# A hybrid streaming block on eight cores: squares before keys and values, earlier row loads, a shorter series

## The edit

It has three parts.

1. DVE forms the sum of squares before `xg_near`; PE turns the squares straight behind tile 1, does two of the eight key/value blocks, spreads the reciprocal, and then does the other six.
2. `decay_rates` is merged: each step of the series is one instruction (add a constant, multiply by z) in place of two, 18 steps in place of 27 for parts 1 and 2. Part 1 stands ahead of the wait for `inv_rms`, part 2 behind `conv(0)`.
3. `bias_rows` lies in `after_lower` and is loaded ahead of the last `o_attn` slab, once tile 6 is done; `gain_rows` is loaded ahead of `o_lru` slab 0, once tile 7 is done. `o_lru` slab 0 goes to `rows_early`, and `out` slab 0 to the ring. The keys still wait for `gated`.

```diff
-EARLY = [("o_attn", 7)] + [("o_lru", i) for i in range(8)] + [("out", 0)]
+EARLY = [("o_attn", 7)] + [("o_lru", i) for i in range(8)]
...
-        gain_rows, bias_rows = rows_wide[0:2, 1, 0:N_LATE], x_wide[0:2, 0:N_HALVES - N_LATE]
+        gain_rows, bias_rows = rows_wide[0:2, 1, 0:N_LATE], after_lower[0:2].rearrange("p a k t -> p (a k t)")[:, 0:N_HALVES - N_LATE]
...
-        early = ([rows_wide[:, 0, :], after_lower[:].rearrange("p a k t -> p (a k t)")]
-                 + [rows_early[:, g, :] for g in range(EARLY_SLOTS)])
+        early = [rows_wide[:, 0, :]] + [rows_early[:, g, :] for g in range(EARLY_SLOTS)]
...
-                    sp.wait_ge(lru_done, KB)
-                    sp.dma_start(gain_rows, lates.rearrange("(h t) n -> h t n", h=2)[:, 0, :])\
-                        .then_inc(halves_loaded, 16)
                     sp.wait_ge(gated, KB)
-                    sp.dma_start(bias_rows, late_halves).then_inc(halves_loaded, 16)
                     sp.dma_start(keys[:], sub_keys).then_inc(keys_loaded, 16)
                 if key in EARLY:
 
-                    sp.wait_ge(lru_done, KB - 1 if EARLY.index(key) < 2 else KB)
+                    sp.wait_ge(lru_done, KB - 1 if EARLY.index(key) == 0 else KB)
+                    if EARLY.index(key) == 0:
+                        sp.dma_start(bias_rows, late_halves).then_inc(halves_loaded, 16)
+                    elif EARLY.index(key) == 1:
+                        sp.dma_start(gain_rows, lates.rearrange("(h t) n -> h t n", h=2)[:, 0, :])\
+                            .then_inc(halves_loaded, 16)
...
-                def horner(ns):
+                def series(ns):
                     for n in ns:
-                        chain(v.tensor_tensor(poly, poly, z, ALU.mult))
-                        chain(v.tensor_scalar(poly, poly, 1.0 / (2 * n + 1), None, ALU.add))
+                        chain(v.scalar_tensor_tensor(out=poly, in0=poly, scalar=1.0 / (2 * n + 1), in1=z,
+                                                     op0=ALU.add, op1=ALU.mult))
...
-            v.tensor_tensor(xg_near[:], ib[:, :, T - NEAR:T],
-                            cols("g_mix", KB).unsqueeze(2).to_broadcast([P, KB, NEAR]), ALU.mult)\
-                .then_inc(near_ready, 1)
...
             ins.then_inc(ss_ready, 1)
+            v.tensor_tensor(xg_near[:], ib[:, :, T - NEAR:T],
+                            cols("g_mix", KB).unsqueeze(2).to_broadcast([P, KB, NEAR]), ALU.mult)\
+                .then_inc(near_ready, 1)
...
+            decay_rates(1)
             dve.wait_ge(inv_rms_ready, 1)
...
                 if m == 0:
-                    decay_rates(1)
+                    decay_rates(2)
                 if m == 1:
-                    decay_rates(2)
```

More of the change, by code:

```diff
@@ L648, in decay_rates @@
                     chain(v.tensor_tensor(z, s_, s_, ALU.mult))
-                    chain(v.tensor_scalar(poly, z, 1.0 / (2 * terms + 1), 1.0 / (2 * terms - 1),
-                                          ALU.mult, ALU.add))
-                    horner(range(terms - 2, 3, -1))
-                else:
-                    horner((3, 2, 1, 0))
-                    chain(v.tensor_tensor(poly, poly, s_, ALU.mult))
-                    chain(v.tensor_scalar(poly, poly, 2.0, None, ALU.mult))
+                    chain(v.tensor_scalar(poly, z, 1.0 / (2 * terms + 1), None, ALU.mult))
+                    series(range(terms - 1, 4, -1))
+                else:
+                    series(range(4, 0, -1))
+                    chain(v.scalar_tensor_tensor(out=poly, in0=poly, scalar=1.0, in1=s_, op0=ALU.add, op1=ALU.mult))
                     chain(v.tensor_scalar(z, L, 0.0, None, ALU.min))
-                    chain(v.tensor_tensor(z, z, poly, ALU.subtract))
+                    chain(v.scalar_tensor_tensor(out=z, in0=poly, scalar=-2.0, in1=z, op0=ALU.mult, op1=ALU.add))
                     do(v.tensor_scalar(lam[:, 6, :], z, -LRU_C, None, ALU.mult))
@@ L1126, in _ @@
             lru_tile(1)
-            pe.wait_ge(near_ready, 1)
-            kv_slabs(first_half)
             pe.wait_ge(ss_ready, 1)
@@ L1136, in _ @@
             last.then_inc(sum_ready, 1)
-            kv_slabs(second_half)
+            pe.wait_ge(near_ready, 1)
+            kv_slabs(range(2))
             pe.wait_ge(mat_loaded, 16)
@@ L1144, in _ @@
             last.then_inc(spread_rms, 1)
+            kv_slabs(range(2, KB))
             folded("q", own, first_half)
```

## What the kernel has to compute

```python
xn = rmsnorm(h, norm_mix_g)
lru_x, lru_g, q, k, v, g_lru, g_attn = split(xn @ w_in + b_in)
y_lru = rglru_branch(lru_x, lru_g, ...)          # conv of 4, gates, a scan over time
y_attn = sliding_window_attention(rope(rmsnorm(q)), rope(rmsnorm(k)), v, sinks)
h = h + (sigmoid(g_lru) * (y_lru @ w_o_lru) + sigmoid(g_attn) * (y_attn @ w_o_attn)) @ w_out
hn = rmsnorm(h, norm_ffn_g)
q = hn @ w_q + b_q                               # 8 heads x 2 halves of 128
# top 16 of 128 keys per half, top 16 of the 256 sums, softmax -> gates, experts
h = h + sum over the 16 experts of each head: gate * gelu(hn . u[expert]) * v[expert]
# in rglru_branch:
log_a = LRU_C * r * log_sigmoid(lru_L)           # the decay
```

## Where the time went without the edit

| what | us |
|---|---|
| median of 3 runs (405.25 to 406.4) | 405.89 |
| the profiled execution, device time | 405.57 |
| its span, core 6, the slowest | 403.8 |
| spans of cores 0 to 7 | 398.1, 395.9, 403.2, 401.6, 401.8, 399.2, 403.8, 398.3 |
| PE, DVE, POOL, ACT busy on core 6 | 262.8, 246.0, 180.7, 88.8 |

### Profiler output for the unedited kernel

One profiled execution on the slowest core, in us unless ns is written; L12 is line 12 of the kernel. 1 busy time (PEld: TensorE's weight loads), 2 busy tenths in 40 slices (PEclk: granted clock), 3 DMA queues, 4 the chain that ended last, 5 costly groups with the idle time before them and its releaser, 6 DMA issues.

```text
span 403.8 us, 3633 instructions; the slowest of 8 cores (395.9 to 403.8 us)
## 1 busy us (share of the span) xinstructions
PE 262.8 (65%) x1240; PEld 123.2 (31%) x1240; DVE 246.0 (61%) x499; ACT 88.8 (22%) x143; POOL 180.7 (45%) x154
## 2 busy tenths in 40 slices
PE   5899987799998669995816363460722615409086
PEld 1475553463662135675602020110100101002031
DVE  0973999999999942273579925849046073270640
ACT  2803231166495621041141100110000000000000
POOL 2631170404312200006567675758656566574870
PEclk9599999989999858887665757575685975957669
DMA  6999999965959999816999999999999999999994
GB/s 142 341 329 338 348 316 326 340 227 164 287 161 303 332 333 338 260 64 155 311 325 317 305 314 322 323 330 312 299 330 309 330 307 314 342 304 332 284 339 181
DMA packets 32859, 117.45 MB, mean 291 GB/s; under 512 B 3652, under 2 KB 3908, under 8 KB 32584
## 3 DMA queue, kind: packets, MB, share of 16 engines
q0 software_dynamic: 18432, 67.12, 51.1%
q1 hardware_dynamic: 14408, 50.10, 38.5%
HBM read 116.94 MB, written 0.26 MB: 290 GB/s over the span
## 4 chain that ended last, share of the span: by engine, by line
DMA 25%; PE 24%; DVE 23%; issue 20%; POOL 6%; ACT 2%; SPq 0%; POOLq 0%; DVEq 0%; ACTq 0%
PE bank L1277 5%; DMA ring<-v_emb,expert 5%; PE bank L1216 5%; DVE xc L709 4%; DMA rows_early<-v_emb,expert 4%; DMA ring<-u_emb,expert 4%; DMA x_wide<-late_halves 4%; PE bank L1320 3%; POOL rows_in L457 2%; DMA rows_in<-v_emb,expert 2%; DVE rows_in L999 2%; DMA rows_early<-u_emb,expert 2%; DMA rows_in<-u_emb,expert 2%; DMA ib<-x_t 2%; POOL ring L457 2%
## 5 line engine op out<-in xcount | busy, mean ns | idle before, releaser
L1320 PE MATMUL bank<-ring,w_sel 128*64 128x512 f32 x100 | 32.3, 784 | 40.6 <-DMA ring<-v_emb,expert 30.7
L999 DVE CUSTOM_DVE_ANT_0 ring<-ring,x_wide 128x1024 f32<-128x1024 f32 x26 | 31.8, 1225 | 41.7 <-DMA ring<-u_emb,expert 41.0
L408 POOL TENSOR_TENSOR w_lo<-ring,w_hi 128x1024 fp32r<-128x1024 f32 x8 | 21.7, 2715 | 70.0 <-ACT w_hi L474 66.1
L457 POOL DMA_INDIRECT rows_in<-u_emb,expert x21 | 22.0, 1047 | 59.0 <-DVE expert L976 49.0
L1320 PE MATMUL bank<-rows_in,w_sel 128*64 128x512 f32 x76 | 24.0, 761 | 26.0 <-DVE w_sel L1013 22.2
L1320 PE MATMUL bank<-rows_early,w_sel 128*64 128x512 f32 x64 | 19.7, 748 | 29.3 <-DVE w_sel L1013 27.3
L999 DVE CUSTOM_DVE_ANT_0 rows_in<-rows_in,x_wide 128x1024 f32<-128x1024 f32 x21 | 25.2, 1223 | 19.1 <-DMA rows_in<-u_emb,expert 18.9
L596 ACT ACTIVATE acts<-dots 128x8 f32<-128x8 f32 x8 | 1.7, 209 | 155.0 <-DVEq L1002 132.1
L457 POOL DMA_INDIRECT ring<-u_emb,expert x26 | 26.5, 1021 | 16.4 <-issue 5.9
L457 POOL DMA_INDIRECT ring<-v_emb,expert x25 | 28.8, 1151 | 11.0 <-issue 8.9
L1104 PE MATMUL bank<-ring,xg_near 128*64 128x512 f32 x128 | 29.2, 598 | 1.6 <-DVE kv L740 1.6
(11 more groups left out here) (241 smaller groups left out, 501.1 us busy)
## 6 DMA issues: line engine op xcount, KB each, us to landing
ring<-slabs SPq DMA_DIRECT2D x74, 512.0 KB, 17.4
rows_early<-slabs SPq DMA_DIRECT2D x8, 512.0 KB, 9.6
ib<-x_t SPq DMA_DIRECT2D x8, 256.0 KB, 8.6
row<-rows SPq DMA_DIRECT2D x1, 1344.0 KB, 22.7
keys<-sub_keys SPq DMA_DIRECT2D x1, 1024.0 KB, 17.0
gw<-gates_w SPq DMA_DIRECT2D x1, 512.0 KB, 17.9
rows_wide<-slabs SPq DMA_DIRECT2D x1, 512.0 KB, 5.9
after_lower<-slabs SPq DMA_DIRECT2D x1, 512.0 KB, 6.8
```

Source lines behind the costliest of these rows:

```text
L408: pool.tensor_tensor(w_lo[:, m % 2, :], place(("lru", m)), w_hi[:, m % 2, :].bitcast(F32), ALU.subtract).then_inc(w_lo_ready, 1)
L457: pool.indirect_dma_start(rows_of(i), None, (u_emb, v_emb)[table], bass.IndirectOffsetOnAxis(expert[:, r, GROUPS * h2 + g:GROUPS * h2 + g ...
L999: v.tensor_tensor_reduce(slot, slot, x_wide[:], 1.0, 0.0, ALU.mult, ALU.add, dots[:, batch % 2, g:g + 1]).then_inc(dot_done, 1)
L1320: last = mm(bank[OUT_BANK][OWN * h:OWN * (h + 1), :], w_sel[:, batch % 2, g, :], rows_of(i)[:, HALF * h:HALF * (h + 1)], start=(batch == 0 ...
```

## Timing with the edit

Faster: a run takes 3.4% less time than it did.

| | before | after |
|---|---|---|
| median, us | 405.58 (4 runs, 405.25 to 406.40) | 393.15 (4 runs, 392.45 to 406.37) |
| ratio, with its 95% interval | 1 | 0.966 (0.963 to 0.970) |
| profiled execution: time, span, slowest core | 405.57, 403.8, core 6 | 392.45, 390.6, core 5 |

The changed kernel is faster by 12.4 us. The forecast was 391.6, the range 388.5 to 397.5. A run in which the cores of one die took longer at a lower clock, as in the one of 406.37 (cores 2 and 3 took 402 to 405 us at a mean clock of 0.71 to 0.72, the others under 390), counts in the medians and ranges of this document but not in its ratios.

A forecast was written before the change was run, and what follows sets the result against it. PE and DVE hand the path to each other until the gathers, which are bound by DMA bytes. Parts 1 and 2 give 7.5 us, part 3 6.7, counted as 14.0: 405.57 - 14.0 = 391.6 us, range 388.5 to 397.5.

The forecast's parts named there:

- Part 1: At the squares: PE meets them at 28.0, DVE's first convolution starts at 32.5 for 37.79, 5.2 us earlier; `xg_near` costs nothing.
- Part 2: In the decay series: 18 steps of 0.205 us leave DVE's path, 3.7 us.
- the hole: DVE's wait for `inv_rms`: the first nine series steps, 1.85 us, fit there from 30.1 to 32.0 and cost nothing.
- POOL's locks: DVE steps blocked by POOL: such waits are inherited by the next DVE instruction; none of the long step's 2.1 us saved.
- What arrives: Up to the scores: the smaller of DVE's 8.9 us and PE's waits of 6.5, plus 1.0 of clock: 7.5 (6.5 to 8.5).
- Slabs: Weight slabs in the DMA queue: lru tile has 4 us of cover, out and query slabs some 7; they cost nothing.
- Part 3: Row loads before the output product: PE's 7.6 us wait goes, y is late next, first out slab at 143.9; 6.7 us.
- The gathers: Final stretch, bound by its bytes: the first gather starts 14 us earlier and the gathers stay the same 220 us.
- (a): Rival: the early shift is lost and only the row loads pay, gain 6.7, 398.9 us; chance 0.12.
- (b): Rival: late out or query slabs hold PE by 3 to 4 us, 395 us; chance 0.06.
- (c): Rival: the denser start brings the 0.81 clock grant forward to 28 us, slower at 411 us; chance 0.03.
- (d): Rival: the row loads land late all the same, 7.5 remain, 398.1 us; chance 0.02.

The follow-up runs named there:

- squares_alone: The kernel before with only part 1, DVE's `xg_near` behind its sums included; 394.79 us, 0.971 of the kernel before.
- after_again: The changed kernel itself, run again as reference beside the second set of experiments; 396.85 us, 0.975 of the kernel before.
- after_third: The changed kernel itself, run again as reference in the third set of experiments; 391.87 us, 0.976 of the kernel before.
- before_again: The kernel before, unchanged, profiled once more on another chip; core 6's first gather stood at 185.9 us, and its time was not compared.
- rows_undone: The changed kernel with part 3 undone, so parts 1 and 2 only; 394.59 us, 0.971 of the kernel before.
- series_alone: The kernel before with only part 2, the series merged and moved; 397.66 us, 0.979 of the kernel before.
- unmerged: The changed kernel with the series in its new places but in the old two-instruction steps; 396.02 us, 0.977 of the kernel before.
- filled_wait: The changed kernel with two unused matmuls in PE's wait for y's second half; 395.56 us, 0.975 of the kernel before.

## Afterwards

### Why the prediction was right

**Part 1.** Right: the first convolution at 32.16 on core 6, forecast 32.5. PE came to the squares at 27.48 and not at 28.0, since it ended tile 1 that much earlier in this execution; the two blocks took 0.1 more than counted. `xg_near` cost nothing: no wait for it is in PE's list.

**Part 2.** The length of a step (0.19 to 0.205) and the place in the hole were right. The step that failed is the one on POOL's locks, which it said are not saved but inherited: 6.4 us of locks on core 6 became 5.3 with part 2 alone, 4.1 with part 1 alone and 0.8 with both, as they fell on shorter instructions' ends or into DVE's waits. The Trainium skill's rule (SBUF — State Buffer, Who interferes with whom) tells who blocks whom, and the trace agrees: beside POOL's work of 58.31 the reduction at 58.94, a form that by the Trainium skill never contends on this chip, kept its 0.69 us, while the multiplication at 56.79, with two SBUF inputs, took 2.11 for 0.69 beside the work of 55.47 (squares_alone). It is a rule on overlap, and the overlap moves with the schedule; I had used it as if the sum of locks were kept. The error did no harm to the forecast, since PE's 6.5 us set the smaller side. The lost locks, with the clock, are also why squares_alone beat the 5.2 that I expected of it.

**What arrives.** Right in mechanism: the smaller of 8.9 and 6.5, and a dip of the clock. PE came to the heads' second transpose at 73.98, where DVE had been ready since 71.41 + 0.22, for 2.35 us; the forecast had 74.9 and 2.4 to spare. The heads moved by 6.9 us on average (forecast 6.5) and the stretch from there to y's end became 1.3 shorter (forecast 1.0), 8.25 in all for 7.5, inside the 6.5 to 8.5. Of the 1.3 the clock is 0.9, as the section on each part alone has it. But the forecast was made on core 6, and there y's end moved by 9.1, outside the bounds: 0.5 by the earlier end of tile 1, 7.0 more up to the copy of the heads and 1.7 behind it, where this core had the dip of 1.2 us before.

**Slabs.** Right: PE waits for no DMA from 28 to 166 us on any core, so for no out or query slab, and the lru tiles' products follow one another without a gap in the chain.

**Part 3.** The wait went, and y was late next, as forecast. Its size was off. PE stood at y at 134.36, not at 137.9, and waited 2.51 us and not 0.5. The terms that I had taken for the way there, 2.9 us for the rows' products and 5.1 for four slabs, came from rows of 145 to 158 us, where the grant was 0.50 up to 151; after, they took 1.80 and 4.43, and PE asked for the rows at 128.12, 1.8 before the 129.9 of the forecast. Even this wait is short by the clock: all eight cores of after_again and after_third waited 3.9 us, where the 0.81 came later. The second four slabs took 6.04 us where I had 5.5: the dip had 0.4 in the sum, and against the 4.9 of cores 1 and 7, which had none, it cost 1.2. So from y's end to the first out slab core 6 gained 6.0 us, forecast 6.7, and the eight cores 5.6. That the first out slab stands at 142.91, forecast 143.9, is two errors of opposite sign: y 1.6 us early, and the slab 0.6 later behind it than counted.

**The gathers.** Right: 219.85 us on average before and 219.76 after. The first gather came 13.2 us earlier on average. Core 6 itself came 16.0 us earlier at its end (403.77 to 387.74; 15.2 of it at the first gather), 2.0 more than the forecast's 14.0, but then it is no longer the slowest: core 5 starts its gathers at 168.0 too and takes 222.6 for them, against 219.7. A sum that is made on the slowest core holds for the time only as long as that core stays the slowest; here that turned 16.0 into 13.1 in the profiled executions (405.57 to 392.45). That this is only 0.9 from the 14.0 that I had counted is in part luck: the one error hid the other.

**The rivals.** (a) fell with y's end at 136.8, (b) and (d) with PE's list of waits, (c) with the grant: on core 6 it is 1.00 up to 126 us. Behind that it is 0.81, which in the kernel before began between 134 and 138 (mean 0.84). The place is not the kernel's: in after_third, the same kernel, the 0.81 began at 132 to 134 us on the six cores that had it, and in before_again on cores 6 and 7 at 64 us. So rival (c) did not come about here, but what it priced, an early 0.81, does occur in single executions of the kernel before.

### What to carry to other kernels

Where two engines hand the path to each other, an edit on one gives at most what the other had waited, so price both and take the smaller; two edits that free the same waits do not add (7.5 and 5.8 us gave 8.3). Do not take a lock or a stall from a row as a constant that the next instruction inherits: ask what will stand in that place. A matmul's length from a stretch behind an idle wait carries the low clock with it, and two unused matmuls in such a wait kept the clock up on seven of eight cores and gave 1.7 us on average at that place.

### What the runs showed of the hardware

The grant that stays at 0.81 or 1.00 through the output product and the queries is set for pairs of cores, and changes from one execution to the next. In after_again, from 150 to 162 us, core 1:

```profile
150.00:162.00 12.00, 11.41 (x153) 8.70 (x150) 8.51 (x37) 4.11 (x13) 0.00 (x0) 1.00 0.95 309
```

and core 2:

```profile
150.00:162.00 12.00, 11.65 (x110) 7.61 (x108) 5.46 (x21) 2.04 (x8) 0.00 (x0) 0.81 1.00 329
```

Cores 0, 1, 6 and 7 had 1.00 there and cores 2 to 5 had 0.81. In every profile here the two cores 0 and 1, 2 and 3, 4 and 5, 6 and 7 stand at the same level in this stage (but for short stretches at the change), while the two pairs of a die may differ. From the first out slab to the first gather it is 22.5 to 22.6 us at 1.00 and 25.0 to 25.1 at 0.81 in the kernel before, the changed one and those with parts of it: 2.5 us, whatever the kernel. In the first profile of the changed kernel all cores had 0.81; in rows_undone, squares_alone, series_alone and unmerged all had 1.00. Whether a kernel makes one of the levels likelier, one profile of each cannot tell. The 2.5 us are as large as the effects of the last experiments, and a reason to compare stages ahead of it. The Trainium skill (TensorE: Matmul & The Clock Gate, Seeing it yourself) has a limiter that puts a whole die at 13/16 of the clock. The ratio fits the 0.81; that the whole die goes together does not hold here, and the measurement decides.

At the heads and at y the grant of 0.50 came with waits of 1.9 to 3.9 us of PE and ended by itself, some 3 to 6 us after work began again. It lay mostly behind the end of the wait, over work that was dense again, which is why it does not show in a list of waits. Why some cores went without it behind the same waits, as core 3 of before_again and seven cores of series_alone at the heads and cores 1 and 7 of the changed kernel's first profile at y, and why core 0 of filled_wait had it with the wait partly filled, stays open. One case has no wait ahead of it: core 3 of the changed kernel's first profile fell to 0.50 at 130.9 us, with PE at work, behind the rows' small products that start at 128.3.
